# Selecting the 256 largest scores of a row: a threshold built bit by bit in place of 32 rounds of eight

**Profiler page.** The page is one execution under the profiler, slowest core; times in us unless marked ns, Lnnn a source line. Parts: engine busy times, 40 slices in busy tenths (PEclk is TensorE's granted clock), DMA queues, the critical chain, the costliest instruction groups (busy, mean ns, idle before and its releaser), DMA issues. The chain is left out here.

```text
span 3119.8 us, 39662 instructions
## 1 busy us (share of the span) xinstructions
PE 2862.5 (92%) x15920; PEld 2599.7 (83%) x15920; DVE 1336.5 (43%) x2127; ACT 666.3 (21%) x1204; POOL 962.7 (31%) x495
## 2 busy tenths in 40 slices
PE   4789998769998498999999999899699999999999
PEld 3647877756775298999999999798699999999999
DVE  4157898787541343222222224456614222222222
ACT  3142221643342121000110002144402100011000
POOL 4103440002240154323333235322243323333332
PEclk9899999875598699999999999899899999999999
DMA  3221222523003321111111111123211111111112
GB/s 103 79 66 53 88 82 77 183 57 93 28 24 95 113 92 41 41 47 44 44 41 47 40 47 41 57 70 113 96 42 48 43 45 40 47 42 45 40 47 78
DMA packets 103765, 196.50 MB, mean 63 GB/s; under 512 B 24205, under 2 KB 58125, under 8 KB 103373
## 3 DMA queue, kind: packets, MB, share of 16 engines
q1 hardware_dynamic: 103650, 194.97, 19.6%
HBM read 169.92 MB, written 46.06 MB: 69 GB/s over the span
## 5 line engine op out<-in xcount | busy, mean ns | idle before, releaser
L1850 POOL TENSOR_TENSOR unit_low<-unit_raw,unit_high 128x1024 fp32r<-128x1024 f32 x160 | 449.9, 2812 | 1237.7 <-DVE unit_high L1846 1237.0
L2142 DVE TENSOR_TENSOR x_t<-x_t,m_ps 128x1092 f32<-128x1092 f32 x128 | 165.3, 1292 | 522.9 <-PE m_ps L1863 522.9
L1863 PE MATMUL m_ps<-m_hidden_high,unit_high 128*128 128x364 f32 x1536 | 341.4, 330 | 2.9 <-POOL m_hidden_low L2049 2.7
L1863 PE MATMUL m_ps<-m_hidden_high,unit_low 128*128 128x364 f32 x1536 | 339.6, 329 | 0.0
L1863 PE MATMUL m_ps<-xg_high,unit_high 128*128 128x364 f32 x1536 | 339.2, 329 | 0.0
L1863 PE MATMUL m_ps<-xg_low,unit_high 128*128 128x364 f32 x1536 | 338.8, 329 | 0.0
L1863 PE MATMUL m_ps<-m_hidden_low,unit_high 128*128 128x364 f32 x1536 | 338.6, 328 | 0.0
L1863 PE MATMUL m_ps<-xg_high,unit_low 128*128 128x364 f32 x1536 | 338.0, 328 | 0.0
L2130 DVE TENSOR_TENSOR m_relu<-m_relu,rstd_all 128x1092 f32<-128x1092 f32 x64 | 83.0, 1296 | 583.4 <-ACT m_relu L2076 583.4
L2076 ACT ACTIVATE m_relu<-m_ps 128x1092 f32<-128x1092 f32 x64 | 69.3, 1084 | 1210.3 <-PE m_ps L1863 1210.3
L1863 PEld LDWEIGHTS m_ps<-m_hidden_high,unit_high 128*128 128x128 f32 x1536 | 265.4, 188 | 11.8 <-POOL m_hidden_low L2049 7.7
(11 more groups left out here) (292 smaller groups left out, 4176.1 us busy)
## 6 DMA issues: line engine op xcount, KB each, us to landing
unit_raw<-w_units SPq DMA_DIRECT2D x160, 512.0 KB, 3.5
w_raw<-w_in SPq DMA_DIRECT2D x48, 256.0 KB, 2.9
proj_rows<-rows SPq DMA_DIRECT2D x32, 256.0 KB, 2.0
s_win<-win_cache SPq DMA_DIRECT2D x2, 3968.0 KB
sw_rows<-proj_rows SPq DMA_DIRECT2D x16, 384.0 KB, 3.8
proj_rows<-rows SPq DMA_DIRECT2D x36, 128.0 KB, 1.8
s_x<-xt SPq DMA_DIRECT2D x8, 546.0 KB, 3.7
x_t<-xt SPq DMA_DIRECT2D x4, 1092.0 KB, 11.2
```

Of the source, the lines that this page charges most:

```text
L1850: self.nc.gpsimd.tensor_tensor(self.wl[slot][:, :], self.raw[:, slot, :], self.wh[slot][:, :].bitcast(F32), ALU.subtract).then_inc(self.w_ ...
L1863: last = self.nc.tensor.matmul(ps[:, c, 0:CH], w[wslot][:, wk], v[:, k, c, :], start=(k == 0 and n == 0), stop=(k == nk - 1 and n == 2))
L2142: nc.vector.tensor_tensor(d.x[:, n, :, :], d.x[:, n, :, :], ps[s][:, :, 0:CH], ALU.add).then_inc(d.taken[s], 1)
```

**Starting point.**

- time, median of 3 runs: 3125.63 us (3101.14 to 3127.19)
- span of the profiled execution: 3119.8 us (which of the three times is its own is not recorded)
- mean granted TensorE clock, share of 2.4 GHz: 0.930
- busy: PE / DVE / ACT / POOL: 2862.5 / 1336.5 / 666.3 / 962.7 us
- selection rounds, first to last start, in `stage_project`: 261.6 to 536.4 us
- in `stage_window`: 549.9 to 665.9 us
- in `stage_sparse`: 675.7 to 890.4 us
- scores of `stage_sparse` on VectorE (L1035), first to last start: 675.0 to 942.7 us

**Computes.**

```python
topk = min(TOPK_MAX, s // 4)                    # 256
sc = index_scores(qi_blk, wi_blk, ki)
sc = jnp.where(pos[None, None, :] <= tb[None, :, None], sc, NEG)
_, idx = lax.top_k(sc, topk)
dist = tb[None, :, None] - idx
o_a = sparse_attend(qa_blk, take_rows(k_a, idx), take_rows(v_a, idx), dist >= 0, dist, table_a)
```

**Modification.** The 256th largest score of each row is found as a bit pattern. One pass counts the scores from 0 up and so fixes the sign; 31 more passes try one bit each: the scores not below the trial bound are counted by a `tensor_scalar` with an accumulated sum, and two small operations on a 128x6 tile keep or drop the bit and set the next. All six tiles go through a pass together. Six last steps, one for each tile, turn the bounds into masks, with a scan that keeps only as many of the equal scores as there is room for. Of these 38 steps 30 are in the projection stage, 8 in the window stage; the sparse stage has none. GpSimd there waits for a tile's mask at each tile.

```diff
-ROUNDS_1, ROUNDS_2 = 114, 142
+NSEL = len(SEL_TILES)
+BITS = 31
+SELECT_1 = 30
...
-def topk_round(nc, link, work, m8, n):
-    j, r = ROUNDS[n]
-    v = work[:, WORK_OFF[j]:WORK_OFF[j] + P * (j + 1)]
-    link(nc.vector.max(m8[:, :], v))
-    link(nc.vector.match_replace(v, m8[:, :], v, SENT))
-    if r == TOPK // 8 - 1:
-        link(nc.vector.tensor_scalar(v, v, SENT, NEG, ALU.not_equal, ALU.mult))
+class Select:
+    STEPS = BITS + 1 + NSEL
...
+    def step(self, dve, y):
+        nc = self.nc
+        bound = self.bound[:, :].bitcast(F32)
+        if y <= BITS:
+            for x in range(NSEL):
+                v = self.scores(x)
+                dve.wait_ge(self.done, self.n)
+                nc.vector.tensor_scalar(self.junk[:, 0:v.shape[1]], v, bound[:, x:x + 1] if y else 0.0, 0.5 - TOPK, ALU.is_ge, ALU.add,
+                                        accum_out=self.count[:, x:x + 1]).then_inc(self.done, 1)
+                self.n += 1
+            dve.wait_ge(self.done, self.n)
+            said = self.count[:, :].bitcast(I32)
+            if y == 0:
+                self.mark(nc.vector.tensor_scalar(self.bound[:, :], said, 31, 1 << 30, ALU.arith_shift_right, ALU.bitwise_xor))
+            else:
+                b = BITS - y
+                self.mark(nc.vector.tensor_scalar(self.flip[:, :], said, 31, b, ALU.logical_shift_right, ALU.logical_shift_left))
+                dve.wait_ge(self.done, self.n)
+                self.mark(nc.vector.scalar_tensor_tensor(out=self.bound[:, :], in0=self.flip[:, :], scalar=1 << (b - 1) if b else 0,
+                                                         in1=self.bound[:, :], op0=ALU.bitwise_xor, op1=ALU.bitwise_xor))
+            return
+        x = y - BITS - 1
+        v = self.scores(x)
+        w = v.shape[1]
+        junk, tied, top = self.junk[:, 0:w], self.tied[:, 0:w], bound[:, x:x + 1]
+        dve.wait_ge(self.done, self.n)
+        self.mark(nc.vector.tensor_scalar(junk, v, top, None, ALU.is_gt, ALU.add, accum_out=self.count[:, x:x + 1]))
+        self.mark(nc.vector.tensor_scalar(tied, v, top, None, ALU.is_equal))
+        dve.wait_ge(self.done, self.n)
+        self.mark(nc.vector.tensor_scalar(self.room[:, x:x + 1], self.count[:, x:x + 1], -1.0, float(TOPK), ALU.mult, ALU.add))
+        self.mark(nc.vector.tensor_tensor_scan(junk, tied, tied, 0.0, ALU.add, ALU.max))
+        dve.wait_ge(self.done, self.n)
+        self.mark(nc.vector.scalar_tensor_tensor(out=tied, in0=junk, scalar=self.room[:, x:x + 1], in1=tied, op0=ALU.is_gt, op1=ALU.mult))
+        dve.wait_ge(self.done, self.n)
+        self.mark(nc.vector.scalar_tensor_tensor(out=junk, in0=v, scalar=top, in1=tied, op0=ALU.is_lt, op1=ALU.max))
+        dve.wait_ge(self.done, self.n)
+        nc.vector.tensor_scalar(v, junk, NEG, None, ALU.mult).then_inc(self.done, 1)
...
 def stage_project(...):
-                r1 = ROUNDS_1 * (n + 1) // len(steps)
-                for r in range(r0, r1):
-                    if ROUNDS[r][1] == 0:
-                        dve.wait_ge(S["masked"], SEL_TILES.index(ROUNDS[r][0]) + 1)
-                    topk_round(nc, link, work, m8, r)
+                r1 = SELECT_1 * (n + 1) // len(steps)
+                for y in range(r0, r1):
+                    if y == 0:
+                        dve.wait_ge(S["masked"], NSEL)
+                    sel.step(dve, y)
...
 def stage_sparse(...):
-                if h == 0 and (j, TOPK // 8 - 1) in ROUNDS[ROUNDS_2:]:
-                    pool.wait_ge(topk, sum(2 + (r == TOPK // 8 - 1) for x, r in ROUNDS[ROUNDS_2:] if x <= j))
+                if h == 0:
+                    pool.wait_ge(sel.ready, SEL_TILES.index(j) + 1)
...
-                r1 = ROUNDS_2 + (len(ROUNDS) - ROUNDS_2) * min(t + 1, spread) // spread
-                for n in range(r0, r1):
-                    topk_round(nc, link, work, m8, n)
...
 def stage_window(...):
-                r1 = ROUNDS_1 + (ROUNDS_2 - ROUNDS_1) * (t + 1) // (NJ + 2)
-                for r in range(r0, r1):
-                    topk_round(nc, link, work, m8, r)
+                r1 = SELECT_1 + (sel.STEPS - SELECT_1) * (t + 1) // (NJ + 2)
+                for y in range(r0, r1):
+                    sel.step(dve, y)
```

More of the change, by code:

```diff
@@ L120 @@
 WORK_W = _o
-ROUNDS = [(j, r) for j in SEL_TILES for r in range(TOPK // 8)]
-ROUNDS_1, ROUNDS_2 = 114, 142
-assert ROUNDS[ROUNDS_2][0] >= SEL_TILES[-2]
+NSEL = len(SEL_TILES)
+BITS = 31
+SELECT_1 = 30
 def build_program(nc, a, o):
@@ L149, in build_program @@
             work = c1.enter_context(nc.sbuf_tensor("select_work", [P, WORK_W], F32))
+            sel = Select(nc, c1, work)
             with ExitStack() as c2:
@@ L154, in build_program @@
                 stage_start(nc, a, xh, xl, rstd, ident, table)
-                stage_project(nc, a, xh, xl, rstd, ident, work, proj, kiwi, smask, table, strips, wstrips)
+                stage_project(nc, a, xh, xl, rstd, ident, work, sel, proj, kiwi, smask, table, strips, wstrips)
             used = sorted(int(s) for s in nc.released_uncleared_semaphores)
@@ L161, in build_program @@
                     keys = SparseKeys(nc, c3)
-                    stage_window(nc, a, ident, work, proj, wstrips, obp, keys, strips)
-                    stage_sparse(nc, a, ident, work, proj, oa, keys, smp, table, smask, used)
+                    stage_window(nc, a, ident, sel, smp, proj, wstrips, obp, keys, strips)
+                    stage_sparse(nc, a, ident, work, sel, proj, oa, keys, smp, table, smask, used)
                 stage_sample(nc, a, ident, smp, proj, oas, obs, own)
@@ L174, in build_program, with __init__, sb, scores @@
         stage_mlp(nc, a, d, 1, 2, o["y_t"])
-def topk_round(nc, link, work, m8, n):
-    j, r = ROUNDS[n]
-    v = work[:, WORK_OFF[j]:WORK_OFF[j] + P * (j + 1)]
-    link(nc.vector.max(m8[:, :], v))
-    link(nc.vector.match_replace(v, m8[:, :], v, SENT))
-    if r == TOPK // 8 - 1:
-        link(nc.vector.tensor_scalar(v, v, SENT, NEG, ALU.not_equal, ALU.mult))
+class Select:
+    STEPS = BITS + 1 + NSEL
+    COUNT_OPS = NSEL
+    def __init__(self, nc, ctx, work):
+        def sb(name, shape, dt=F32):
+            return ctx.enter_context(nc.sbuf_tensor("select_" + name, shape, dt))
+        self.nc, self.work = nc, work
+        self.junk = self.tied = None
+        self.count = sb("count", [P, NSEL])
+        self.room = sb("room", [P, NSEL])
+        self.flip = sb("flip", [P, NSEL], I32)
+        self.bound = sb("bound", [P, NSEL], I32)
+        self.done = ctx.enter_context(nc.semaphore("select_done"))
+        self.ready = ctx.enter_context(nc.semaphore("select_ready"))
+        self.n = 0
+    def scores(self, x):
+        j = SEL_TILES[x]
+        return self.work[:, WORK_OFF[j]:WORK_OFF[j] + P * (j + 1)]
+    def mark(self, ins, n=1):
+        ins.then_inc(self.done, 1)
+        self.n += n
+    def step(self, dve, y):
[35 more added lines that the diff above has]
+        nc.vector.tensor_scalar(v, junk, NEG, None, ALU.mult).then_inc(self.done, 1)
+        self.n += 1
+        dve.wait_ge(self.done, self.n)
+        nc.vector.memset(self.room[:, x:x + 1], 0.0).then_inc(self.ready, 1)
@@ L294, in _, with stage_project @@
             last.then_inc(sum_mm, 1)
-def stage_project(nc, a, xh, xl, rstd, ident, work, proj, kiwi, smask, table, strips, wstrips):
+def stage_project(nc, a, xh, xl, rstd, ident, work, sel, proj, kiwi, smask, table, strips, wstrips):
     NGR = len(GROUPS)
@@ L331, in stage_project @@
         wks = sb("sample_work", [TS, SKEYS + SPAD])
+        sel.junk = rl[:, 0, :]
         m8 = sb("top8", [P, 8])
@@ L812, in load, with stage_sparse @@
         sp.dma_start(self.strip[:, :, :], strips.rearrange("h p n -> p h n")).then_inc(self.all_in, 16)
-def stage_sparse(nc, a, ident, work, proj, oa, keys, smp, table, smask, used):
+def stage_sparse(nc, a, ident, work, sel, proj, oa, keys, smp, table, smask, used):
     ITEMS = [(j, h) for j in range(SEQ // P) for h in range(AH)]
@@ L843, in stage_sparse @@
         psx = ctx.enter_context(nc.psum_tensor("sa_ps_x", [P, 512], F32))
-        topk = sem("topk")
-        m8 = sb("top8", [P, 8])
         q_in = [sem(f"q_in{i}") for i in range(2)]
@@ L1010, in _ @@
         def _(dve):
[L1011 to L1019, removed]
             for t in range(NI + 2):
@@ L1037, in _ @@
                                                    accum_out=mx[:, t % 4:t % 4 + 1]).then_inc(maxed, 1)
-                r1 = ROUNDS_2 + (len(ROUNDS) - ROUNDS_2) * min(t + 1, spread) // spread
-                for n in range(r0, r1):
-                    topk_round(nc, link, work, m8, n)
-                r0 = r1
                 if t >= 2 and ITEMS[t - 2][1] == AH - 1:
@@ L1055, with stage_window @@
 OBW = BW + 2 * BH
-def stage_window(nc, a, ident, work, proj, wstrips, obp, keys, strips):
+def stage_window(nc, a, ident, sel, smp, proj, wstrips, obp, keys, strips):
     JOBS = []
@@ L1078, in stage_window @@
         NR, AHEAD = 8, 6
-        m8 = sb("top8", [P, 8])
```

(7 more changed lines are left out.)

**Predicted.** TensorE was taken to bound the projection, VectorE close behind, and the sparse stage after its first 16 items. 3126 - 17 (sparse items) + 4 (projection) - 5 (window) - 35 (clock) = 3073 us, between 3005 and 3120.

**Outcome.** Change in run time: +1.5%.

The changed kernel took 3153.36 us (median of 4 runs, 3148.71 to 3190.84) against 3123.85 us of the kernel before (4 runs): a ratio of 1.0154, 95% interval 1.0097 to 1.0212. It is slower, by 29.5 us or 1.5%; whether by as much as 2% the interval leaves open.

What follows compares the result with a forecast made beforehand.

Steps and rivals of the forecast that it cites:

- The window stage: Window stage: 8 selection steps, some 47 us, replace 28 rounds, some 60 us; 5 us saved.
- the way to the other side: Projection: lumps of 6 us hold up VectorE's weight splits and norms, TensorE starves 40 us, clock stays low: 3145 us.
- The projection: Projection stage: 30 steps of 186 us against 114 rounds of 177 us; 4 us lost.
- The price of a pass: Counting pass over six tiles on VectorE: 5.4 us, with small operations 6.2 us.
- VectorE's slack: Projection stage: VectorE's idle time takes most of the selection's cost, leaving 4 us lost.
- The first sixteen items of the sparse stage: Start of sparse stage: rounds take 38 us where TensorE's own work needs some 21; 17 us saved.
- off the path from the third tile on: Sparse stage after the first 16 items: TensorE is the full engine, so removing VectorE's rounds saves nothing there.
- The clock: Sparse stage: with VectorE free TensorE's stream is dense sooner; level rises 80 us earlier, 35 us come back.
- The prediction's other figure: Sparse stage: if the clock level rises as soon as tile 2 begins, 80 us come back.

**Why the prediction was wrong.**

It forecast 3073 us, 53 less than the 3126 it started from; the kernel got slower by 29.5 us, and its profiled span by 32.1. Between forecast and spans lie 85 us: 38 in the window stage, 35 in the clock, 9 in the first items of the sparse stage and 6 in the projection, with 3 the other way behind these stages.

**The window stage, forecast at 5 us saved, cost 33 us: this is the main cause.** The step set VectorE's eight selection steps (of 4 to 8 us each) against the 28 rounds (of about 2 us each) that they replace, found some 13 us less work and let 5 of them come off the stage. VectorE's work did fall, from 95.4 to 82.9 us, and the stage grew from 126.0 to 159.1 us. In this stage VectorE, ScalarE and TensorE hand short jobs of about 4.4 us (24 in 106 us in the kernel before) to each other through two or three buffers. While VectorE is in a step of 3.8 to 7.8 us that chain runs dry, and waits of 3.6 to 7.1 us follow. Given out two or three operations at a time, the same steps left the stage at 122.7 us and the kernel at 3117 us in place of 3153; the kernel before, with its own rounds bunched three or four at a time, had its stage go from 126.0 to 173.4 us. The mean clock of the stage goes with it: 0.69 with the steps whole, 0.83 with them cut up, 0.87 before. The prediction did see lumps, but only as the way to the other side, and put them in the projection, where cutting them up moved the next stage by only 1.4 us.

**The projection, forecast at 4 us lost, cost 10.4 us.** The price of a pass was right (6.2 us forecast, 6.3 measured); what failed is that VectorE's slack takes most of the rest. 30 passes are 189 us of selection where 114 rounds had been 177, and TensorE then waited 11.3 us for split weights, against 2.2. With 27 passes in the projection (170 us), given out one operation at a time, that wait was 1.9 us and TensorE's last projection matmul started as early as in the kernel before (530.8 against 530.9 us; 546.6 in the changed kernel).

**The first sixteen items of the sparse stage, forecast at 17 us saved, saved 8.** The kernel before without its 50 sparse rounds shows the same 8.1 us. The items of the first two tiles need about 2.0 us each without the rounds (32.7 us for sixteen), not the 1.3 that the step assumed for TensorE, which is busy for 32.3 of 33 us there. That VectorE is off the path from the third tile on was right: 35 of the rounds, 84 us, went from there, and the stretch from the first masked score to the last took 226.7 us where it had taken 226.9.

**The clock, forecast at 35 us given back, gave nothing.** The step took a denser TensorE to rise sooner. In the two profiles the clock rose at the same place of the work, 2 to 3 us behind the start of the turn (the transposition) of the queries of tile 6, though VectorE had been freed in one. In the kernels of this study that have no selection in the sparse stage, the stage took 234 us with a rise at the turn before that, 259 us at this one, and 321 us with a rise only 3 us before its last score; the two groups of times of the kernel before (3093 to 3102 and 3120 to 3128 us) lie about as far apart as the first two. The prediction's other figure, 80 us for a rise as soon as the third tile begins, is too large by its own rates: the 153 us at 0.50 from there (716 to 869 us) would give back some 67. The Trainium skill's page "TensorE: Matmul & The Clock Gate" says, in Part 1, that the engine is throttled by default and that activity releases it; by that the gate would have opened soon after 700 us, when TensorE is shown busy without a gap, and the trace does not agree: 0.50 for 170 us more. What decides when the clock rises was not found.

**What to carry to other kernels.**

Work put into the gaps of a short pipeline is best cut finer than one job of it: here, with jobs of about 4.4 us, rounds of 2 us spread out, or two or three operations at a time, left the stage at 123 to 126 us, and pieces of 4 to 8 us made it 159. Ask for the longest piece, not for the sum, and check what the engine waits for right behind the piece. Before moving work into a stage whose limiting engine is fed by another, read how many microseconds the feeder has to spare in that stage; there, three passes in thirty decided. And where a clock level differs from run to run, compare stages by their traces, at the same level, before believing medians.

**What the runs showed of the hardware.**

A stream on TensorE that the profile shows as busy throughout can stay at the 1.2 GHz level for hundreds of microseconds: from 699 to 984 us with 27 passes in the projection, while the same stream rose about 134 us into the sparse stage in two other runs. In seven of the eight traces the rise came 1 to 3 us behind the start of a batch of four transposes that turns the next queries (at 808, 869 and 904 us in three of them); in the eighth, at 984 us, it came without one, and most such batches brought none.

A `tensor_scalar` that also sums its output is not as fast as a plain one: a counting pass over the six tiles took 5.7 us, and the plain pass that ended the masks of the kernel before 3.4. In the last steps of the changed kernel both forms go over the same scores with the same bound of each row, 5.6 us for the six tiles with the sum and 3.5 without. The Trainium skill's page "VectorE: DVE Perf Modes" gives, in its perf-mode tier table, a doubled rate for `tensor_scalar` on fp32 in SBUF; the plain form agrees with that here (694 ns for 1024 columns with constants, 748 with a bound for each row, where MAX8 takes 1222), and the summing form does not (1220 and 1279 ns).
